# Routed blocks of a mixture of experts taken two at a time: both gathers of a pair together, loads and scatters of the last pair behind them

## The chip, the cores and the metric

The kernel runs on one core of one Trainium2 chip. The metric is device time in microseconds (us) for one execution of the whole program, as the median of several runs. Lower is better.

## The reference

Two transformer blocks run one after the other on 512 tokens of width 1024. The second ends in a mixture of 64 experts, and that is the part the change touches:

```python
def expert_block(args):
    toks, ws, e = args
    xb = u_pad[toks]                                    # gather up to 128 token rows
    hid = jax.nn.silu(xb @ we_gate[e]) * (xb @ we_up[e])   # 1024 -> 256, twice
    return (hid @ we_down[e]) * ws[:, None]             # 256 -> 1024
y_slots = lax.map(expert_block, (...))
routed = jax.ops.segment_sum(y_slots, slot_tok, num_segments=N + 1)[:N]   # scatter-add
return routed + shared
```

Each token goes to 8 experts, so 4096 rows are spread over the experts. All is float32.

## The kernel before

The program is written engine by engine, with an order set by hand and explicit semaphores; nothing reorders it. The first 1570 us or so are the first block, the second block's mixer, the router and the shared expert. Then comes the routed stage, a loop over 48 blocks of 128 row slots. A block is two halves of 64 slots, and each half belongs to one expert; the halves are processed side by side on TensorE, in "lanes". Even blocks (p = 0) use lanes 0 and 1, odd blocks (p = 1) lanes 2 and 3. A lane holds the weights of one expert (`moe["gu"]` for gate and up, `moe["dn"]` for down) and keeps them as long as its halves stay with that expert. There is one copy for each lane, so new weights can only come in when the block that used the old ones is through.

What each engine does for a block b of parity p:

- GpSimd (`gather`, `load_down`, `scatter`, `weights`) issues, in this order, the gather of the rows of a later block into `moe["X"][:, p]`, two indirect loads of down weights (a lane that keeps its expert loads nothing), the scatter-add of a finished block's result `moe["y"][:, p]` to memory, and a copy of the routing weights. A scatter waits for the landing of the scatter before it (`y_added`).
- SyncE (`load`) runs over the list of weight changes: a gate load of 1 MB, then an up load of 1 MB. Each waits for the one of its kind before it to land, and for its lane to be free.
- TensorE: `block_up` (32 matmul instructions, 64 in the trace, into banks 2 and 3), `block_transposes` of the next block's rows in two halves of four (banks 0 and 1), `hidden_transposes` (two, banks 4 and 7), `block_down` (8 instructions, 16 in the trace, banks 5 and 6).
- ScalarE: `block_rows` copies the transposed rows out of banks 0 and 1, `block_gate` applies silu to bank 2.
- VectorE: `block_hidden` multiplies gate and up, `block_hidden_T` copies the transposed product, `block_out` scales the result into `moe["y"]`.

TensorE's order for one block was: up of b, first half of the transposes of b+1, hidden transposes of b, second half of the transposes of b+1, down of b. After the last block the two halves of the sum are read back, normed and stored.

Of the kernel before, what the change touches and what calls it, by code (L numbers as in the profile page):

```python
# [11 lines left out]
TT = T // P  # L12
# [59 lines left out]
def two_blocks(nc, A, out_T, u_rows, y_rows):  # L72
# [7 lines left out]
    with ctx:  # L80
# [232 lines left out]
        LAST_PICK = moe["dn"][:, 0, D:D + T].rearrange("p (t n) -> p t n", n=P)  # L313
        LAST_INV = sq[:, :, 0:P]
# [423 lines left out]
        def _(pool_eng):  # L738
# [125 lines left out]
            def scatter(b, p, added):  # L864
                pool_eng.tensor_copy(rows_out[p][:, :], moe["out"][:, bass.ds(b, 1)]).then_inc(S("rows_back"), 1)
                pool_eng.wait_ge(S("rows_back"), b + 1)
# [27 lines left out]
            pool_eng.wait_ge(S("sh_gu"), TT)  # L894
            for p in range(2):
                gather(p, p)
                weights(p, p)
# [7 lines left out]
            load_down(2, 0, 5)  # L905
            scatter(0, 0, 1)
            weights(2, 0)
# [11 lines left out]
            load_down(pairs_but_one * 2 + 1, 1, pairs_but_one * 4 + 2)  # L919
            scatter(pairs_but_one * 2 + (-1), 1, pairs)  # L920
            weights(pairs_but_one * 2 + 1, 1)
# [8 lines left out]
        def _(pe):  # L930
# [737 lines left out]
            def block_up(b, p):  # L1668
# [12 lines left out]
            def down_free(b, loaded, value):  # L1681
                pe.wait_ge(S(loaded), value)
                for half in range(2):
                    pe.wait_ge(S("y_copied"), b * 2 + (2 * TT + half - 1))

            def hidden_transposes(b, p):
                for f in range(2):
# [4 lines left out]
            def block_down(b, p):  # L1692
                for k in range(2):
                    pe.wait_ge(S("hT_done"), b * 2 + (k + 1))
                    for half in range(2):
                        for c in range(2):
                            at = k * D + 512 * half
                            ins = nc.tensor.matmul(rows_of(banks[5 + half], c), columns_of(moe["hidT"][:, p, :], k, c),  # L1698
# [17 lines left out]
            for half in range(2):  # L1716
                block_transposes(0, 0, 1, half)
            block(0, 0, 1, "we_down_in", 32)
            block(1, 1, 2, "we_down_in", 64)
# [5 lines left out]
            block(pairs_but_one * 2, 0, pairs, "down_loaded0", pairs_but_one * 32)  # L1725
            block_up(pairs_but_one * 2 + 1, 1)
# [1413 lines left out]
```

## Time and profile before

| what | value |
|---|---|
| median of 3 runs | 2192.92 us (2190.19 to 2194.17) |
| the profiled execution | 2191.2 us, its span 2189.3 us |
| TensorE busy, share of the span | 2128.5 us, 97% |
| VectorE, ScalarE, GpSimd | 55%, 33%, 38% |
| mean granted TensorE clock | 0.992 |

The span runs from the first to the last recorded instruction; the 1.9 us around it are start and end of the program. Matmuls are pipelined and their ends are modelled, so that a TensorE that reads as always busy may still be waiting a little between groups: the starts of instructions tell more than the busy share.

### The profile page before, as it was taken

The page shows a single profiled execution, that of the slowest core. Times are in us where ns is not written, and L with a number is a line of the kernel's source. Part 1 is how long each engine was busy: PE and PEld are TensorE (multiplying, and loading weights), DVE is VectorE, ACT ScalarE, POOL GpSimd, SP SyncE. Part 2 cuts the span into 40 slices and gives each one's busy share as a digit, 9 for nine tenths or more (in the row PEclk, how much of TensorE's full clock was granted, in tenths as well). Part 3 has the DMA queues.
Part 4 walks back from the last instruction along what each step waited for, and adds up shares of the span by engine and source line. Part 5 has one row for each costly group of instructions (what it writes and reads, how often), then busy time and mean ns, then how long its engine had stood idle before and what let it go on. Part 6 is the DMA issues. An engine that isn't in the chain of part 4 may idle for free.

```text
span 2189.3 us, 31516 instructions
## 1 busy us (share of the span) xinstructions
PE 2128.5 (97%) x11788; PEld 1525.1 (70%) x11789; DVE 1213.6 (55%) x1893; ACT 716.8 (33%) x1118; POOL 841.6 (38%) x600
## 2 busy tenths in 40 slices
PE   6999899999989999999999999999999999999998
PEld 5877667788868777777777778876655555555555
DVE  6566755889982448599999685246521212121213
ACT  5335754333341324344444346223111111111112
POOL 4331123434443324334334356532144444444443
PEclk9999999999999999999999999999999999999999
DMA  5230222454633322333333312331778899899886
GB/s 167 77 97 30 68 78 79 166 179 154 210 144 126 106 60 79 106 101 101 106 97 103 96 63 94 137 101 78 294 230 296 291 341 311 320 341 342 319 296 200
DMA packets 172462, 360.37 MB, mean 165 GB/s; under 512 B 18807, under 2 KB 108023, under 8 KB 153421
## 3 DMA queue, kind: packets, MB, share of 16 engines
q1 hardware_dynamic: 136880, 256.81, 33.5%
q0 software_dynamic: 28336, 85.91, 12.6%
q10 hardware_dynamic: 7148, 16.33, 2.2%
q8 instruction: 64, 1.05, 0.2%
q14 instruction: 34, 0.27, 0.0%
HBM read 391.73 MB, written 33.11 MB: 194 GB/s over the span
## 4 chain that ended last, share of the span: by engine, by line
PE 86%; DMA 5%; DVE 3%; ACT 3%; POOL 2%; issue 1%; SPq 1%; ACTq 0%; DVEq 0%; POOLq 0%
PE bank L943 25%; PE bank L1677 14%; PE bank L1365 12%; PE bank L1698 7%; PE bank L1264 5%; PE bank L1444 3%; DMA arena<-in_we_gate 2%; PE bank L1656 2%; PE bank L1079 1%; PE bank L1451 1%; PE bank L1529 1%; DMA arena<-in_w_up 1%; PE bank L952 1%; PE bank L1114 1%; PE bank L960 1%
## 5 line engine op out<-in xcount | busy, mean ns | idle before, releaser
L1677 PE MATMUL bank<-arena,hn 128*64 128x256 f32 x3072 | 343.2, 382 | 6.6 <-DMA arena<-in_we_gate 4.6
L1677 PEld LDWEIGHTS bank<-arena,hn 128*64 128x64 f32 x3072 | 224.3, 138 | 137.8 <-issue 32.0
L822 POOL TENSOR_TENSOR w_low_flat<-arena,in_high 128x1024 fp32r<-128x1024 f32 x71 | 184.4, 2619 | 278.4 <-ACT in_high L2018 278.3
L2973 DVE TENSOR_TENSOR inv<-inv,bank 128x128 f32<-128x128 f32 x96 | 23.3, 284 | 318.2 <-PE bank L1677 318.2
L1698 PE MATMUL bank<-arena 128*64 128x512 f32 x768 | 175.4, 598 | 0.3 <-DVE arena L2979 0.3
L789 POOL TENSOR_TENSOR w_low<-arena,w_high 128x2048 fp32r<-128x2048 f32 x22 | 104.2, 4736 | 158.9 <-ACT w_high L1940 158.9
L2987 DVE SCALAR_TENSOR_TENSOR sq<-bank,arena 128x512 f32<-128x512 f32 x96 | 72.1, 751 | 148.6 <-PE bank L1698 146.8
L1365 PE MATMUL bank<-in_x,in_high 128*128 128x512 f32 x384 | 154.2, 402 | 0.0
L1365 PE MATMUL bank<-in_x,w_low_flat 128*128 128x512 f32 x384 | 151.0, 393 | 0.0
L1365 PE MATMUL bank<-x_low,in_high 128*128 128x512 f32 x384 | 150.7, 393 | 0.0
L943 PE MATMUL bank<-x_high,w_high 128*128 128x512 f32 x336 | 133.4, 397 | 1.1 <-POOL w_low L789 1.1
L943 PE MATMUL bank<-x_high,w_low 128*128 128x512 f32 x336 | 132.3, 394 | 0.0
L943 PE MATMUL bank<-x_low,w_high 128*128 128x512 f32 x336 | 132.3, 394 | 0.0
L2305 ACT ACTIVATE inv<-bank 128x256 f32<-128x256 f32 x48 | 18.4, 384 | 315.3 <-PE bank L1677 315.3
L2300 ACT ACTIVATE hn<-bank 128x512 f32<-128x512 f32 x96 | 57.3, 598 | 189.2 <-PE bank L1656 189.2
L871 POOL DMA_INDIRECT y_halves<-sq,rows_out x47 | 76.2, 1621 | 107.0 <-DMA y_halves<-sq,rows_out 61.5
L880 POOL DMA_INDIRECT arena<-in_we_down,arena x92 | 93.0, 1011 | 56.2 <-POOL arena L876 39.7
L1698 PEld LDWEIGHTS bank<-arena 128*64 128x64 f32 x768 | 51.1, 136 | 90.4 <-issue 82.5
L2529 DVE SCALAR_TENSOR_TENSOR arena<-arena,small 128x512 f32<-128x512 f32 x84 | 97.1, 1156 | 3.0
L2417 DVE RECIPROCAL inv<-inv 128x512 f32<-128x512 f32 x20 | 67.0, 3352 | 53.7 <-ACT inv L1755 53.7
L757 POOL TENSOR_TENSOR w_low<-arena,z_w_high 128x2048 fp32r<-128x2048 f32 (+2 forms) x12 | 61.8, 5151 | 89.5 <-ACT z_w_high L1765 89.5
L1365 PEld LDWEIGHTS bank<-in_x,w_low_flat 128*128 128x128 f32 x384 | 72.1, 188 | 17.0
(507 smaller groups left out, 4909.8 us busy)
## 6 DMA issues: line engine op xcount, KB each, us to landing
arena<-in_we_gate SPq DMA_DIRECT2D x49, 1024.0 KB, 8.1
arena<-in_we_up SPq DMA_DIRECT2D x49, 1024.0 KB, 9.1
arena<-in_w_in SPq DMA_DIRECT2D x38, 1024.0 KB, 5.4
arena<-in_w_ada SPq DMA_DIRECT2D x12, 2048.0 KB, 8.0
arena<-in_w_up SPq DMA_DIRECT2D x22, 1024.0 KB, 11.3
arena<-in_w_in SPq DMA_DIRECT2D x17, 512.0 KB, 5.3
arena<-in_w_out SPq DMA_DIRECT2D x4, 2048.0 KB, 8.7
arena<-in_w_down SPq DMA_DIRECT2D x4, 2048.0 KB, 9.5
```

Of the source, the lines that this page charges most:

```text
L789: pool_eng.tensor_tensor(up_low(pair), w, up_high(pair).bitcast(f32), ALU.subtract)\
L822: pool_eng.tensor_tensor(in2_tile(j, "low"), in2_tile(j, "whole"), in2_tile(j, "high").bitcast(f32), ALU.subtract).then_inc(S("w_low"), 1)
L871: pool_eng.indirect_dma_start(y_rows, bass.IndirectOffsetOnAxis(rows_out[p][:, :], 0), moe["y"][:, p, :], None, bounds_check=2 * Y_ROWS - ...
L880: pool_eng.indirect_dma_start(moe["dn"][:, 2 * p + c, :], None, A["we_down"].rearrange("e (p k) n -> (e p) (k n)", k=2), bass.IndirectOffs ...
L943: ins = nc.tensor.matmul(out, w, x, start=k == 0 and n == 0, stop=k == KD - 1 and n == 2)
L1264: ins = nc.tensor.matmul(banks[DOWN_BANK[t]][:, :], w, x, start=k == HID_ORDER[0] and n == 0, stop=k == HID_ORDER[-1] and n == 2)
L1365: ins = nc.tensor.matmul(banks[i % 2][:, :], w[:, k, :], x, start=k == 0 and n == 0, stop=k == KD - 1 and n == 2)
L1677: ins = nc.tensor.matmul(rows_of(banks[2 + part][:, 0:FE], c), columns_of(moe["xT"][:, p, :], k, c), moe["gu"][:, 2 * p + c, at:at + FE], ...
L1698: ins = nc.tensor.matmul(rows_of(banks[5 + half], c), columns_of(moe["hidT"][:, p, :], k, c), moe["dn"][:, 2 * p + c, at:at + 512], start= ...
L2417: nc.vector.reciprocal(inv[:, j % 2, :], inv[:, j % 2, :]).then_inc(S("qk_inv"), 1)
L2529: ins = nc.vector.scalar_tensor_tensor(out, w[:, k, :], C_ACT[:, k:k + 1], out, ALU.mult, ALU.add)
L2987: nc.vector.scalar_tensor_tensor(moe["y"][:, p, 512 * half:512 * half + 512], banks[5 + half][:, :], moe["wcol"][:, p:p + 1], moe["g2"][:, ...
```

## The change

Blocks go in pairs on all engines. TensorE does up of b and of b+1 back to back, then the transposes of b+2 and b+3 with the hidden transposes of b and b+1 between their halves, then down of b and of b+1. So that the two blocks of a pair don't share accumulators, down of the odd block moves from banks 5 and 6 to banks 3 and 1, which up and the transposes also use, with new waits for them. GpSimd issues both gathers of a pair, then load, scatter and weights of one block and of the other. ScalarE and VectorE follow the same order. The first pair and the last pair are written out by hand.

```diff
+        DOWN_BANKS = ((5, 6), (3, 1))
...
-            with pool_eng.Fori(2, pairs) as i:
-                pool_eng.wait_ge(S("moe_tr"), i * 4 + (-2))
-                gather(i * 2, 0, i * 4 + (-2))
-                load_down(i * 2 + (-1), 1, i * 4 + (-1))
-                scatter(i * 2 + (-3), 1, i)
-                weights(i * 2 + (-1), 1)
-                pool_eng.wait_ge(S("moe_tr"), i * 4)
-                gather(i * 2 + 1, 1, i * 4)
-                load_down(i * 2, 0, i * 4 + 1)
-                scatter(i * 2 + (-2), 0, i)
-                weights(i * 2, 0)
...
+            with pool_eng.Fori(1, pairs_but_one) as i:
+                for p in range(2):
+                    pool_eng.wait_ge(S("moe_tr"), i * 4 + (2 * p + 2))
+                    gather(i * 2 + (p + 2), p, i * 4 + (p + 1))
+                for p in range(2):
+                    load_down(i * 2 + p, p, i * 4 + (p + 3))
+                    scatter(i * 2 + (p - 2), p, i + p)
+                    weights(i * 2 + p, p)
...
+                if p == 1:
+                    pe.wait_ge(S("xT_done"), b * 2 + (half - 1))
+                elif half == 1:
+                    pe.wait_ge(S("y_copied"), b * 2 + (2 * TT - 4))
...
+                    if p == 0 and part == 1:
+                        pe.wait_ge(S("y_copied"), b * 2 + (2 * TT - 1))
+                    if p == 1:
+                        pe.wait_ge(*((S("gate_through"), b + 2) if part == 0 else (S("moe_hid"), b * 2)))
...
-            def block(b, p, gathers, loaded, value):
-
-                block_up(b, p)
-                block_transposes(b + 1, 1 - p, gathers, 0)
-                hidden_transposes(b, p)
-                down_free(b, loaded, value)
-                block_transposes(b + 1, 1 - p, gathers, 1)
-                block_down(b, p)
...
+            def pair_rest(b, gathers, loaded, values):
+
+                block_transposes(b + 2, 0, gathers, 0)
+                hidden_transposes(b, 0)
+                block_transposes(b + 2, 0, gathers, 1)
+                block_transposes(b + 3, 1, gathers, 0)
+                hidden_transposes(b + 1, 1)
+                block_transposes(b + 3, 1, gathers, 1)
+                block_down(b, 0, loaded[0], values[0])
+                block_down(b + 1, 1, loaded[1], values[1], b * 2 + 8)
+
+            for p in range(2):
+                for half in range(2):
+                    block_transposes(p, p, 1, half)
+                block_up(p, p)
+            pair_rest(0, 2, ("we_down_in", "we_down_in"), (32, 64))
             with pe.Fori(1, pairs_but_one) as i:
 
-
-                for p in range(2):
-                    block(i * 2 + p, p, i + (p + 1), f"down_loaded{p}", i * 32)
...
+                block_up(i * 2, 0)
+                block_up(i * 2 + 1, 1)
+                pair_rest(i * 2, i + 2, ("down_loaded0", "down_loaded1"), (i * 32, i * 32))
+            for p in range(2):
+                block_up(pairs_but_one * 2 + p, p)
+                hidden_transposes(pairs_but_one * 2 + p, p)
+                block_down(pairs_but_one * 2 + p, p, f"down_loaded{p}", pairs_but_one * 32)
```

On TensorE, in the loop of the routed stage, one block before the change was up (weights in `arena`, rows in `hn`), four transposes, two hidden transposes (`inv`), four transposes and down:

```order
L1677 MATMUL bank<-arena,hn 64x256 x32
L1653 ISA
L1656 MATMUL bank<-shp,hn 128x128 x4
L1688 REGISTER_ALU
L1689 MATMUL bank<-shp,inv 128x128 x2
L1684 REGISTER_ALU x2
L1656 MATMUL bank<-shp,hn 128x128 x4
L1698 MATMUL bank<-arena 64x512 x8
```

The same place of the changed kernel, from the second up of a pair to the end of the transposes:

```order
L1682 MATMUL bank<-arena,hn 64x256 x32
L1650 ISA
L1657 MATMUL bank<-shp,hn 128x128 x4
L1690 REGISTER_ALU
L1691 MATMUL bank<-shp,inv 128x128 x2
L1654 ISA
L1657 MATMUL bank<-shp,hn 128x128 x4
L1652 ISA
L1657 MATMUL bank<-shp,hn 128x128 x4
L1690 REGISTER_ALU
L1691 MATMUL bank<-shp,inv 128x128 x2
L1657 MATMUL bank<-shp,hn 128x128 x4
```

The other up stands ahead of these rows and both downs behind them: what stood between one up and its down now stands once for two.

On GpSimd, half of the loop's body before the change (one block: a gather into `hn`, two down loads from `in_we_down`, a scatter to `y_halves`):

```order
L858 COPY rows_in<-arena 128x1
L861 DMA hn<-u_rows,rows_in 128x1024
L876 ISA
L876 COPY arena<-arena 128x2
L877 REGISTER_ALU
L880 DMA arena<-in_we_down,arena 128x2048 x2
L865 ISA
L865 COPY rows_out<-arena 128x1
L866 REGISTER_ALU
L867 ISA
L869 REGISTER_ALU
L871 DMA y_halves<-sq,rows_out 1024x1024
```

The same place of the changed kernel, the first rows of the loop's body:

```order
L859 COPY rows_in<-arena 128x1
L860 REGISTER_ALU
L862 DMA hn<-u_rows,rows_in 128x1024
L909 REGISTER_ALU
L859 ISA
L859 COPY rows_in<-arena 128x1
L862 DMA hn<-u_rows,rows_in 128x1024
L876 REGISTER_ALU
L877 ISA
L877 COPY arena<-arena 128x2
L878 REGISTER_ALU
L881 DMA arena<-in_we_down,arena 128x2048 x2
```

The second gather has moved ahead of the first block's down loads; the first block's scatter, and loads and scatter of the second block, follow in the old order among themselves.

## Rows read from the trace of the kernel before

**Rows 1.** The page, its head.

```profile
span 2189.3 us, 31516 instructions
```

**Rows 2.** The page: the costliest group.

```profile
L1677 PE MATMUL bank<-arena,hn 128*64 128x256 f32 x3072 | 343.2, 382 | 6.6 <-DMA arena<-in_we_gate 4.6
```

**Rows 3.** Windows of the routed stage: busy us by engine, granted clock, DMA share, GB/s.

```profile
1603.00:1747.00 144.00, 144.00 (x1082) 81.12 (x1080) 29.44 (x72) 18.96 (x36) 65.48 (x96) 1.00 0.88 302
1747.00:1800.00 53.00, 50.96 (x368) 29.23 (x366) 10.66 (x25) 6.33 (x12) 20.43 (x31) 0.97 0.90 341
```

**Rows 4.** The chain that ended last, in order of time: start, us, what.

```profile
1603.47 6.91 PE bank L1677 x64
...
1747.89 6.93 PE bank L1677 x64
```

**Rows 5.** Timeline of one block, TensorE, ScalarE, VectorE: start, us, engine, line, tiles.

```profile
1944.29 7.08 PE L1677 MATMUL bank<-arena,hn 128*64 128x256 f32 x64
...
1951.29 0.66 PE L1656 MATMUL bank<-shp,hn 128*128 128x128 f32 x4
...
1951.82 0.52 PE L1689 MATMUL bank<-shp,inv 128*128 128x128 f32 x2
...
1951.98 0.60 ACT L2300 ACTIVATE hn<-bank 128x512 f32<-128x512 f32 x1 [3.65 <-PE bank L1656]
...
1952.30 0.65 PE L1656 MATMUL bank<-shp,hn 128*128 128x128 f32 x4
1952.88 3.65 PE L1698 MATMUL bank<-arena 128*64 128x512 f32 x16
...
1955.80 1.54 DVE L2987 SCALAR_TENSOR_TENSOR sq<-bank,arena 128x512 f32<-128x512 f32 x2 [3.12 <-PE bank L1698]
...
1956.37 7.08 PE L1677 MATMUL bank<-arena,hn 128*64 128x256 f32 x64
```

**Rows 6.** Timeline of the start of the routed stage, TensorE and ScalarE.

```profile
1576.32 1.04 PE L1656 MATMUL bank<-shp,hn 128*128 128x128 f32 x8
...
1587.37 0.60 PE L1656 MATMUL bank<-shp,hn 128*128 128x128 f32 x4
...
1588.01 0.60 ACT L2300 ACTIVATE hn<-bank 128x512 f32<-128x512 f32 x1 [0.24 <-PE bank L1656]
```

**Rows 7.** Timeline around block 17: SyncE's gate loads, TensorE's up.

```profile
1747.72 7.08 PE L1677 MATMUL bank<-arena,hn 128*64 128x256 f32 x64
...
1752.01 0.35 SPq L678 DMA_DIRECT2D arena<-in_we_gate  x1
...
1758.99 0.34 SPq L678 DMA_DIRECT2D arena<-in_we_gate  x1
...
1767.10 0.35 SPq L678 DMA_DIRECT2D arena<-in_we_gate  x1
...
1776.94 0.34 SPq L678 DMA_DIRECT2D arena<-in_we_gate  x1
...
1786.09 8.81 PE L1677 MATMUL bank<-arena,hn 128*64 128x256 f32 x64 [2.04 <-DMA arena<-in_we_gate]
1786.20 0.35 SPq L678 DMA_DIRECT2D arena<-in_we_gate  x1
```

**Rows 8.** Timeline of TensorE around block 41.

```profile
2079.42 8.81 PE L1677 MATMUL bank<-arena,hn 128*64 128x256 f32 x64 [2.53 <-DMA arena<-in_we_gate]
```

**Rows 9.** The line of the scatter, 45 instructions from 1600 to 2150 us.

```profile
DMA to landing us min/median/max: 6.1/10.4/16.5
```

**Rows 10.** Timeline: GpSimd after one down, and the last blocks.

```profile
1944.66 0.19 POOL L876 COPY arena<-arena 128x2 uint32 x1 [1.40 <-PE bank L1698]
...
1949.30 1.63 POOL L871 DMA_INDIRECT y_halves<-sq,rows_out  x1 [1.04 <-issue]
...
2141.25 7.08 PE L1677 MATMUL bank<-arena,hn 128*64 128x256 f32 x64
...
2155.18 1.59 POOL L871 DMA_INDIRECT y_halves<-sq,rows_out  x1 [6.84 <-DVE sq L2987]
```

More of the change, by code:

```diff
@@ L894, in _ @@
             pool_eng.wait_ge(S("sh_gu"), TT)
+            pool_eng.memset(rows_out[0][:, :], 0).then_inc(S("rows_back"), 1)
             for p in range(2):
@@ L1679, in block_up @@
                     ins.then_inc(S(("moe_gate", "up_through")[part]), 1)
[L1681 to L1684, printed above, removed]
             def hidden_transposes(b, p):
+                if p == 1:
+                    pe.wait_ge(S("hT_done"), b * 2)
                 for f in range(2):
@@ L1695, in block_down @@
                     for half in range(2):
+                        if k == 0 and half == 1 and copied is not None:
+                            pe.wait_ge(S("xT_done"), copied)
                         for c in range(2):
                             at = k * D + 512 * half
-                            ins = nc.tensor.matmul(rows_of(banks[5 + half], c), columns_of(moe["hidT"][:, p, :], k, c),
+                            ins = nc.tensor.matmul(rows_of(banks[DOWN_BANKS[p][half]], c), columns_of(moe["hidT"][:, p, :], k, c),
                                                    moe["dn"][:, 2 * p + c, at:at + 512], start=k == 0, stop=k == 1)
@@ L1706, in _ @@
             pairs = pairs_but_one + 1
-            def block(b, p, gathers, loaded, value):
-                block_up(b, p)
-                block_transposes(b + 1, 1 - p, gathers, 0)
-                hidden_transposes(b, p)
-                down_free(b, loaded, value)
-                block_transposes(b + 1, 1 - p, gathers, 1)
-                block_down(b, p)
[L1716 to L1719, printed above, removed]
-            with pe.Fori(1, pairs_but_one) as i:
-                for p in range(2):
-                    block(i * 2 + p, p, i + (p + 1), f"down_loaded{p}", i * 32)
-            block(pairs_but_one * 2, 0, pairs, "down_loaded0", pairs_but_one * 32)
-            block_up(pairs_but_one * 2 + 1, 1)
-            hidden_transposes(pairs_but_one * 2 + 1, 1)
-            down_free(pairs_but_one * 2 + 1, "down_loaded1", pairs_but_one * 32)
-            block_down(pairs_but_one * 2 + 1, 1)
+            def pair_rest(b, gathers, loaded, values):
[12 more added lines that the diff above has]
+            pair_rest(0, 2, ("we_down_in", "we_down_in"), (32, 64))
+            with pe.Fori(1, pairs_but_one) as i:
+                block_up(i * 2, 0)
+                block_up(i * 2 + 1, 1)
+                pair_rest(i * 2, i + 2, ("down_loaded0", "down_loaded1"), (i * 32, i * 32))
+            for p in range(2):
+                block_up(pairs_but_one * 2 + p, p)
+                hidden_transposes(pairs_but_one * 2 + p, p)
+                block_down(pairs_but_one * 2 + p, p, f"down_loaded{p}", pairs_but_one * 32)
             pe.wait_ge(S("vector_made"), VECTOR_MADE["last_pick"])
@@ L2310, in _ @@
             pairs = pairs_but_one + 1
-            block_rows(0, 0)
-            block_gate(0, 0)
-            block_rows(1, 1)
-            with act.Fori(1, pairs) as i:
-                for b, p in ((i * 2 + (-1), 1), (i * 2, 0)):
-                    block_gate(b, p)
-                    block_rows(b + 1, 1 - p)
-            block_gate(pairs_but_one * 2 + 1, 1)
+            for p in range(2):
+                block_rows(p, p)
+                block_gate(p, p)
+            for p in range(2):
+                block_rows(2 + p, p)
+            with act.Fori(1, pairs_but_one) as i:
+                for p in range(2):
+                    block_gate(i * 2 + p, p)
+                for p in range(2):
+                    block_rows(i * 2 + (2 + p), p)
+            for p in range(2):
+                block_gate(pairs_but_one * 2 + p, p)
             nc.scalar.activation(RECIP[:, 0:TT], EPS_COLUMN.to_broadcast([P, TT]), ACT.Sqrt)
@@ L2986, in block_out @@
                     dve.wait_ge(S(("moe_y", "down_through")[half]), b + (1 + 2 * half))
-                    nc.vector.scalar_tensor_tensor(moe["y"][:, p, 512 * half:512 * half + 512], banks[5 + half][:, :],
+                    nc.vector.scalar_tensor_tensor(moe["y"][:, p, 512 * half:512 * half + 512], banks[DOWN_BANKS[p][half]][:, :],
                                                    moe["wcol"][:, p:p + 1], moe["g2"][:, 512 * half:512 * half + 512],
@@ L2997, in _ @@
             pairs = pairs_but_one + 1
-            block_hidden(0, 0)
-            block_hidden_T(0, 0)
-            block_out(0, 0, 1)
-            with dve.Fori(1, pairs) as i:
-                for b, p, added in ((i * 2 + (-1), 1, i), (i * 2, 0, i + 1)):
-                    block_hidden(b, p)
-                    block_hidden_T(b, p)
-                    block_out(b, p, added)
+            with dve.Fori(0, pairs_but_one) as i:
+                for p in range(2):
+                    block_hidden(i * 2 + p, p)
+                for p in range(2):
+                    block_hidden_T(i * 2 + p, p)
+                for p in range(2):
+                    block_out(i * 2 + p, p, i + 1)
+            block_hidden(pairs_but_one * 2, 0)
+            block_hidden_T(pairs_but_one * 2, 0)
+            block_out(pairs_but_one * 2, 0, pairs)
             dve.wait_ge(S("w_known"), pairs_but_one * 2 + 3)
```

14 lines of the change are left out of this document (6 added, 8 removed).

## The prediction, made before the changed kernel ran

> **What bounds the kernel now.** I read the page first, then TensorE's waits by stage, the windows and one block of the timeline. The span is 2189.3 us [rows 1]; the table gives TensorE 97% of it, and the windows show the routed stage fuller still: 144.00 of 144 us busy at a granted clock of 1.00, while the DMA engines stand at 0.88 [rows 3]. Six pairs of blocks take 1747.89 − 1603.47 = 144.42 us, or 24.07 a pair [rows 4]. So TensorE's own instructions set the pace. What one pair is made of is read from the starts [rows 5]: up 7.00 (1944.29 to 1951.29), four transposes 0.53, two hidden transposes 0.48, four transposes 0.58, down 3.49 (1952.88 to 1956.37); twice that is 24.16. The up group's 3072 matmuls are 48 blocks of 64, and 4.6 us of its idle time is put down to gate loads [rows 2].
>
> TensorE is stopped twice only: 2.04 us ahead of up of block 17 and 2.53 ahead of up of block 41, both by a gate load [rows 7, 8], 4.57 together. The up behind each reads 8.81 instead of 7.08, in a window with a granted clock of 0.97 [rows 3, 7, 8], so a stop costs another 1.7. Those places are where four lanes change expert within a pair: the gate loads form a chain, each waiting for the one before, with links of 6.98, 8.11, 9.84 and 9.26 us [rows 7].
>
> **The change, part by part.** *TensorE in the loop.* The same matmuls are issued; only their neighbours change. What can get shorter is the middle: transposes and hidden transposes take 1.59 a block now, 3.18 a pair, in ten instructions each, that is 0.16 an instruction. Eight transposes in one row took 1.04 [rows 6], 0.13 each; twenty by 0.13 are 2.60. Two ups back to back take 6.91 (first start to last end, [rows 4]) + 7.00, two downs 2 × 3.49. Sum 13.91 + 2.60 + 6.98 = 23.49. The middle is still six groups with semaphores between, so I take 23.6. Upper bound, if every group costs what it does now (four of 0.53, two of 0.48): 13.91 + 3.08 + 6.98 = 23.97. Lower bound 23.49. Gain 24.07 − 23.6 = 0.47 a pair, over 22 pairs (the first and last of 24 are apart): **−10.3** (−2.2 to −12.8).
>
> *The hand-off of banks 0 and 1.* Both blocks' transposes now go through the same two banks within 2.7 us, so ScalarE must have emptied a bank before its second use. Its copy starts 0.69 after the transposes do and takes 0.60 (1951.29, 1951.98, [rows 5]): the bank is free 1.29 after the start. Its next use comes after 0.53 (bank 0), about 0.3 (hidden) and 0.53 (bank 1), at 1.37: 0.08 to spare. I put 0.02 on each of 44 hand-offs, **+1.0**; with a lateness of 0.1 it is +4.4, with none 0.
>
> The Trainium skill, "Perfetto Trace Analysis", section "Matmuls", advises that independent groups rotate through different PSUM banks, so that one is emptied under the next; here four groups share two banks. Taken at its worst, with nothing of the copy hidden, TensorE would stand 1.29 − 0.53 = 0.76 at each of 44 hand-offs, +33.4, and the kernel would be slower; the rows speak against that much, because other groups stand between two uses. It is a rival below.
>
> *The down banks.* Odd downs go to banks 3 and 1. Down waits for the last copy out of bank 1, which has all of the even down, 3.49, to finish in. Up of the next pair needs bank 3 only in its second half, 3.5 after its start; VectorE empties two banks in 1.54 and starts 0.57 ahead of the next up (1955.80, 1956.37, [rows 5]), so bank 3 is free in time. Nothing, while VectorE isn't kept waiting for `moe["y"]`; without that cover rival D's price.
>
> *First pair.* The transposes of block 1 stand behind up of block 0 with nothing to cover ScalarE: the second half starts 0.53 behind the first, its copy 1588.01 − 1587.37 = 0.64 behind that, and the copy lasts 0.60 [rows 6], about 1.8 in all. Then up 7.0, the middle 2.7 (two groups fewer hidden), two downs 6.98: 25.5 against 24.07, **+1.5**.
>
> *Tail.* Before, up of block 46 starts at 2141.25 and its scatter is issued at 2155.18, 13.93 later [rows 10]. Now three scatters queue on each other. Block 44's follows its down, which ends 3.49 ahead of the last pair's start, by 0.37 (1944.29 to 1944.66) + 4.64 (to 1949.30) [rows 10]: 1.5 behind that start. It lands after 6.1 [rows 9], 45's is issued 1.0 later and lands 6.1 later, and 46's follows 1.0 after: 15.7. **+1.8** (up to +4 if a landing takes longer).
>
> *Gate loads.* The loads themselves don't move, but their due time does. The first of the four is issued 1752.01 − 1747.72 = 4.29 behind the start of up of block 14 [rows 7], when that up's gate half is through. Up of block 17 was due three blocks after that start, at 36.1, and waited 2.04. Now it is due a pair and one up later: 23.6 + 6.9 = 30.5, so the chain has 26.2 instead of 31.8. Its four links took 34.2. They were stretched by what GpSimd's queue moved beside them: a gather, two down loads and a scatter for every 12 us. Bunched, they lie otherwise. With the issue times of [rows 10] carried to the new order, an estimate, both gathers are issued some 8 to 5 us ahead of that start, the down loads and the first scatter between 3 us ahead and 5 behind, the second scatter about 8.5 behind, and the next gathers at 17: from 9 to 17 GpSimd issues nothing. I take three links at the quiet 6.98 and one at 9.3: 30.3, a wait of 4.1, at both places: 8.2 − 4.57 = **+3.6**. Bounds: four quiet links, 28.0, wait 1.8, −1.0; an unchanged 34.2, wait 8.0, +11.4. The two clock dips stay.
>
> The Trainium skill, "DMA: Bandwidth & Descriptors", section "Queues, rings and completion order", says that each DMA engine goes round-robin between the queues it has work for. By that rule alone a link always shared by two would take twice 6.98, 14.0; the longest in the rows is 9.84, so sharing lasted for a part of it only. If moving GpSimd's queue took all sharing away the chain would be the 28.0 above.
>
> *GpSimd's order.* Gathers go a whole pair ahead: they wait for transposes that ran before the two ups, and have some 14 us to land. The odd block's down load stands behind one scatter issue of 1.63; its down is over 17 us off. Neither costs anything unless the scatter chain holds the queue (a rival). ScalarE and VectorE have the same work and are 33% and 55% busy; nothing.
>
> **Sum.** −10.3 + 1.0 + 1.5 + 1.8 + 3.6 = −2.4. On the profiled execution, 2191.2, that is 2188.8; the median of the runs is 1.7 above it, so **2190.5**.
>
> **The rivals.** *A: the gate chain keeps its 34.2* (other side). The chip's loads are bounded by total traffic, 0.90 in that window [rows 3], not by the order on GpSimd; for it speaks that the bytes are the same in less time. Two waits of 8.0: sum −2.4 + 7.8 = +5.4, **2198.3**. It decides from a chain of about 31.5 (wait 5.3), where the sum is zero. Against it: the first link, at 6.98, was quiet.
>
> *B: the waits stay as they are.* The chain shrinks to 28.5 as its due time does: −2.4 − 3.6 = −6.0, **2186.9**. For it: GpSimd's quiet stretch lies where the third and fourth link go.
>
> *C: the middle doesn't get shorter.* If groups keep 0.53 and 0.48, the loop gives 2.2 rather than 10.3: +5.7, **2198.6**; with hand-offs 0.1 late as well, 2202.0. At the page's worst, with the copies fully exposed, 2190.5 + 32.4 = 2222.9.
>
> *D: the scatters hold VectorE.* Both results of a pair now wait for each other: the second scatter is out 1.5 + s1 + 0.84 + s2 after the pair starts, and up needs bank 3 emptied at about 26. That fails where the two landings exceed 23.7; two medians are 20.8, median and longest 26.9 [rows 9]. With 3.0 late in two pairs at each of the two bursts, +12: **2202.5**. GpSimd's loads of the next pair stand behind that scatter and would be late with it.
>
> **How the numbers follow.** Forecast 0.40, A 0.15, B 0.25, C 0.08 and 0.04 for its worst, D 0.08. A fifth of a per cent, 4.4 us, is about what a measurement of this kernel tells from no change: under 2188.5 is faster, over 2197.3 slower. Faster: most of B and the low edge of the forecast, 0.30. Slower: A, C and D, with a little left inside the bound for A and a part of D's size unknown, 0.28. Same: 0.42. The range takes in B with a lower bound on the loop (2184.5) and A and C (2200.5), and leaves out D and C's worst; the forecast's own is 2187 to 2194.
>
> **What the profile will show.** Right: pair starts 23.5 to 23.7 apart outside the bursts; waits for `in_we_gate` of 3 to 5 us at blocks 17 and 41 with an up of 8.8 behind each, and nothing else on TensorE's list of waits; gate issues 7 to 9 us apart there; the first pair 25 to 26 long. Wrong: pairs at 24 (C); gate issues 8 to 10 apart and waits of 8 (A); waits for VectorE's copies or for down weights on TensorE (D), which would say that the order on GpSimd, not on TensorE, decides the time.

## The result, and the profile after

The changed kernel takes 2205.74 us in the median of 9 runs, the kernel before 2192.92 in as many on the same chip. The ratio worked out from all these runs is 1.0048, 95% interval 1.0034 to 1.0062; that of the two medians, 1.0058, lies inside it. The changed kernel is slower, by 7 to 14 us; 2190.5 was forecast. The profiled execution took 2200.7, 9.5 above that of before and 5 under its own median. So what follows accounts for 9.5 us; what a typical run loses beyond that no trace here shows.

Timeline of the changed kernel, the starts of up (x128 is a pair, x64 one block):

```profile
1579.64 7.13 PE L1682 MATMUL bank<-arena,hn 128*64 128x256 f32 x64 [0.74 <-ACT hn L2307]
...
1605.15 13.98 PE L1682 MATMUL bank<-arena,hn 128*64 128x256 f32 x128
1628.57 13.98 PE L1682 MATMUL bank<-arena,hn 128*64 128x256 f32 x128
...
1675.40 13.98 PE L1682 MATMUL bank<-arena,hn 128*64 128x256 f32 x128
1700.92 13.98 PE L1682 MATMUL bank<-arena,hn 128*64 128x256 f32 x128
...
1747.76 13.98 PE L1682 MATMUL bank<-arena,hn 128*64 128x256 f32 x128
1771.17 7.08 PE L1682 MATMUL bank<-arena,hn 128*64 128x256 f32 x64
1785.19 9.29 PE L1682 MATMUL bank<-arena,hn 128*64 128x256 f32 x64 [6.94 <-DMA arena<-in_we_gate]
1803.91 13.98 PE L1682 MATMUL bank<-arena,hn 128*64 128x256 f32 x128
...
2080.94 9.89 PE L1682 MATMUL bank<-arena,hn 128*64 128x256 f32 x64 [7.25 <-DMA arena<-in_we_gate]
...
2147.10 7.08 PE L1682 MATMUL bank<-arena,hn 128*64 128x256 f32 x64
```

An undisturbed pair is 1628.57 − 1605.15 = 23.42 against 24.07 [rows 4]. Where the next start is further off, TensorE stood or ran at its lower clock: 25.52 from 1675.40, 32.74 from 1771.17. What the 22 pairs of the loop have over 23.42 each, summed over such starts, is called **stops** from here on: 26.8 us, against 8.5 over 24.07 before.

The waits of TensorE in the routed stage (us in total, times, longest):

```profile
PE bank L1682 <- DMA arena<-in_we_gate: 15.1, 3, 7.3
PE bank L1753 <- DVE sq L3040: 6.3, 1, 6.3
PE bank L1703 <- DMA arena<-in_we_down,arena: 2.9, 3, 1.9
PE bank L1682 <- ACT hn L2307: 1.5, 2, 0.7
PE bank L1657 <- DMA hn<-u_rows,rows_in: 1.4, 1, 1.4
PE bank L1682 <- DMA arena<-in_we_up: 1.1, 1, 1.1
```

Gate weights are waited for 15.1 us against 4.6 [rows 2], and down weights and up weights now stop TensorE too. The 1.4 for a gather are nothing new: they stand ahead of the first pair, with one of the two waits of 0.7 for ScalarE, and there the kernel before waited 2.1 for ScalarE alone.

The middle of a quiet pair (timeline, TensorE):

```profile
1961.86 0.66 PE L1657 MATMUL bank<-shp,hn 128*128 128x128 f32 x4
1962.35 0.38 PE L1691 MATMUL bank<-shp,inv 128*128 128x128 f32 x2
1962.57 1.29 PE L1657 MATMUL bank<-shp,hn 128*128 128x128 f32 x8
1963.69 0.38 PE L1691 MATMUL bank<-shp,inv 128*128 128x128 f32 x2
1963.91 0.60 PE L1657 MATMUL bank<-shp,hn 128*128 128x128 f32 x4
1964.44 7.09 PE L1703 MATMUL bank<-arena 128*64 128x512 f32 x32
```

It lasts 1964.44 − 1961.86 = 2.58. The hidden transposes take 0.22 from start to start, where they took 0.48 [rows 5]: they no longer come right behind the up whose product VectorE must first make. The eight transposes from 1962.57 take 1.12 to the next start, and some of that is a wait. The last four of them go through bank 0 again, which ScalarE's first copy must have emptied (timeline, ScalarE's first copy and TensorE from the fifth of the eight on):

```profile
1962.55 0.60 ACT L2307 ACTIVATE hn<-bank 128x512 f32<-128x512 f32 x1 [3.65 <-PE bank L1657]
1963.20 0.66 PE L1657 MATMUL bank<-shp,hn 128*128 128x128 f32 x4
```

The copy ends at 1963.15 and the fifth transpose starts 0.05 later, and so it does in all 22 pairs. It starts 0.31 behind the fourth, where one follows another by 0.11 elsewhere in the row: 0.20 a pair, 4.3 us over the loop.

The gate loads of the first burst (timeline, SyncE; the fifth issue is the landing of the fourth load):

```profile
1752.05 0.34 SPq L679 DMA_DIRECT2D arena<-in_we_gate  x1
1759.25 0.34 SPq L679 DMA_DIRECT2D arena<-in_we_gate  x1
1767.24 0.34 SPq L679 DMA_DIRECT2D arena<-in_we_gate  x1
1774.96 0.34 SPq L679 DMA_DIRECT2D arena<-in_we_gate  x1
1785.22 0.35 SPq L679 DMA_DIRECT2D arena<-in_we_gate  x1
```

Windows of a quiet stretch and of the first burst (columns as in [rows 3]):

```profile
1605.00:1675.00 70.00, 69.90 (x542) 40.32 (x540) 14.60 (x37) 9.46 (x18) 32.27 (x49) 1.00 0.83 266
1771.00:1804.00 33.00, 26.02 (x184) 14.54 (x182) 5.21 (x13) 3.15 (x6) 11.09 (x17) 0.90 0.90 343
```

The DMA queues over that chain of loads, 1752 to 1785 us (packets, MB, share of the 16 engines' time; q1 carries SyncE's loads, q0 GpSimd's transfers):

```profile
q1 hardware_dynamic: 1035, 7.56, 59.6%
q0 software_dynamic: 1282, 3.96, 40.4%
```

Together they fill the DMA engines. In the kernel before the shares from 1752 to 1786 were 55.0% and 43.5%.

And the last scatters (timeline, GpSimd):

```profile
2149.70 1.62 POOL L872 DMA_INDIRECT y_halves<-sq,rows_out  x1 [1.03 <-issue]
2156.11 1.63 POOL L872 DMA_INDIRECT y_halves<-sq,rows_out  x1 [1.04 <-issue]
2163.57 1.59 POOL L872 DMA_INDIRECT y_halves<-sq,rows_out  x1 [5.41 <-DMA y_halves<-sq,rows_out]
```

**The account** of the two profiled executions, in us: pace of the loop 22 × (23.42 − 24.07) = −14.3; stops 26.8 − 8.5 = +18.3, of which +11.2 stand in the two pairs that were stopped before (19.5 against 8.3) and +7.1 in four others; first pair 25.51 − 23.88 = +1.6; from up of block 46 to VectorE's last instruction 47.6 − 43.5 = +4.1; ahead of the stage +0.2. That is +9.9, and the spans differ by 9.5 (2198.8 − 2189.3); the last 0.4 come back behind that instruction.

### The profile page after: what moved, and what is told of

Read it like the earlier page. It is cut to its first block, busy times and chain, and to the rows that moved or that the text cites. A ratio compares the mean times of both kernels' runs of the same rounds, so it can differ in the third digit from the quotient of the medians.

```text
span 2198.8 us, 31610 instructions
## 1 busy us (share of the span) xinstructions
PE 2116.9 (96%) x11788; PEld 1524.2 (69%) x11789; DVE 1213.6 (55%) x1893; ACT 716.4 (33%) x1118; POOL 839.2 (38%) x601
## 4 chain that ended last, share of the span: by engine, by line
PE 79%; DMA 10%; DVE 3%; ACT 3%; POOL 2%; issue 2%; SPq 0%; POOLq 0%; ACTq 0%; DVEq 0%
PE bank L940 25%; PE bank L1362 12%; PE bank L1682 10%; PE bank L1261 5%; PE bank L1703 5%; DMA arena<-in_we_gate 3%; PE bank L1441 3%; DMA arena<-in_we_down,arena 2%; DMA y_halves<-sq,rows_out 2%; PE bank L1657 2%; PE bank L1076 2%; PE bank L1448 1%; DMA arena<-in_we_up 1%; PE bank L1526 1%; DMA arena<-in_w_up 1%
## 5 line engine op out<-in xcount | busy, mean ns | idle before, releaser
L1682 PE MATMUL bank<-arena,hn 128*64 128x256 f32 x3072 | 342.1, 383 | 18.6 <-DMA arena<-in_we_gate 15.1
L2540 DVE SCALAR_TENSOR_TENSOR arena<-arena,small 128x512 f32<-128x512 f32 x84 | 101.7, 1210 | 3.0
```

The costliest lines, as they stand in the source:

```text
L1682: ins = nc.tensor.matmul(rows_of(banks[2 + part][:, 0:FE], c), columns_of(moe["xT"][:, p, :], k, c), moe["gu"][:, 2 * p + c, at:at + FE], ...
L2540: ins = nc.vector.scalar_tensor_tensor(out, w[:, k, :], C_ACT[:, k:k + 1], out, ALU.mult, ALU.add)
```

## The experiments

Three questions: what makes the gate chain long, what made the stops, and can the quicker middle be had without them? Each run has a median, of 2 to 12 executions, beside that of the kernel before on its chip (2193.3 to 2194.4). Pace, stops and chain are worked out from the starts of up and of the gate issues in its trace, as above; the chain is that of the first burst, the place around block 17 where four lanes change expert. It has four links, each from one gate issue to the next. An up is due when TensorE would start it if nothing stopped it.

| kernel | median | ratio to before (95%) | pace | stops | chain |
|---|---|---|---|---|---|
| before | 2192.9 | | 24.07 | 8.5 | 34.2 |
| changed | 2205.7 | 1.0034–1.0062 | 23.42 | 26.8 | 33.2 |
| e1 GpSimd interleaved | 2220.6 | 1.0108–1.0141 | 23.42 | 43.8 | 34.5 |
| e2 changed, GpSimd's rows cut | 2172.1 | 0.9880–0.9917 | 23.42 | 0.0 | 3 links 16.4 |
| e3 before, GpSimd's rows cut | 2182.5 | 0.9928–0.9963 | 24.07 | 0.1 | 3 links 18.0 |
| e4 down between the ups | 2207.1 | 1.0042–1.0069 | 23.49 | 34.1 | 34.4 |
| e5 the same, gathers first | 2201.2 | 1.0023–1.0047 | 23.42 | 31.6 | 37.8 |
| e6 changed, scatters cut | 2174.6 | 0.9892–0.9932 | 23.42 | 5.9 | 27.4 |
| e7 changed, down loads cut | 2190.3 | 0.9964–0.9990 | 23.42 | 14.6 | 30.7 |
| e8 e5 with the old first pair | 2197.7 | 0.9999–1.0025 | 23.42 | 32.6 | 34.8 |
| e9 changed, scatters write | 2190.1 | 0.9964–0.9998 | 23.42 | 18.3 | 31.8 |
| e10 changed, two sums | 2203.0 | 1.0016–1.0046 | 23.42 | 28.0 | 33.9 |
| e11 before, fewer transposes | 2186.3 | 0.9955–0.9981 | 23.63 | 9.9 | 34.7 |
| e12 before, odd up sooner | 2217.1 | 1.0083–1.0110 | 24.67 | 15.4 | 33.7 |
| e13 before, hidden ones last | 2200.2 | 1.0022–1.0050 | 24.33 | 7.9 | 35.0 |
| e14 before, hidden ones later | 2188.2 | 0.9971–0.9991 | 23.73 | 14.4 | 34.4 |

Stops are those of one execution each, so differences of a few us between them carry little.

### GpSimd's order

e1 puts GpSimd's old order back inside the changed kernel's pair:

```diff
                 for p in range(2):
                     pool_eng.wait_ge(S("moe_tr"), i * 4 + (2 * p + 2))
-                    gather(i * 2 + (p + 2), p, i * 4 + (p + 1))
-                for p in range(2):
-                    load_down(i * 2 + p, p, i * 4 + (p + 3))
+                    gather(i * 2 + (p + 2), p, i * 4 + (2 * p + 1))
+                    load_down(i * 2 + p, p, i * 4 + (2 * p + 2))
```

> The changed kernel with GpSimd's old order inside the pair: gather, down loads, scatter of one block, then of the other. Theory A (due time: the second up of a pair now stands ahead of the first's down, some 5 us sooner, and the gate chain keeps its length because the bytes set it): gate waits of about 7 us at blocks 17 and 41 stay, chain 32 to 34 us, and the time stays within 3 us of the changed kernel, 2203 to 2209. Theory B (bunching on GpSimd lengthens the chain and delays the loads): the waits fall to 4 or less, the small waits for down loads and gathers go, and the time falls by 8 or more, to under 2198.

It is 15 us slower than the changed kernel, which neither theory gave. Its waits on TensorE:

```profile
PE bank L1681 <- DMA arena<-in_we_gate: 16.9, 2, 8.6
PE bank L1656 <- DMA hn<-u_rows,rows_in: 11.3, 5, 4.4
```

The gate waits stay, as theory A has it, and gathers behind a scatter that waits for another come late five times. So the bunching of the gathers is not what costs: TensorE's new order needs it.

### What the gate chain shares the DMA engines with

e2 cuts every row that GpSimd moves from 1024 (down: 2048) elements to 64, with the same instructions and waits:

```diff
-  pool_eng.indirect_dma_start(moe["X"][:, p, :], None, u_rows[0:T, :], ...
+  pool_eng.indirect_dma_start(moe["X"][:, p, 0:64], None, u_rows[0:T, :].rearrange("t (a f) -> (t a) f", f=64), ...
```

> The changed kernel with GpSimd's gathers, down loads and scatters of the routed stage cut to 64 elements a row, so that the gate and up loads have the DMA engines nearly to themselves (this leaves out most of the data that the routed stage computes on). Theory A: the chain's four links fall to 7.0 each, 28, the waits at blocks 17 and 41 to about 2, every other wait goes, pairs stay at 23.42; the routed loop loses about 20 of its 26.7 us of stops. If the chain stays near 33, traffic was not its cause.

> The kernel before with the same cut of GpSimd's transfers to 64 elements a row (most of the routed stage's data is left out). Theory A: no stops at all, since a chain of 28 is under the 31.8 that it has; pairs stay at 24.07; 8 us less than the kernel before in the loop and some us less in the tail. Beside it the changed kernel with the same cut should then be faster by about 10 us: 14.3 of the loop less 1.6 of the first pair less two stops of 2. Theory C (the pairing itself is dearer on TensorE): it stays slower.

Gate issues of e2 in the same burst:

```profile
1756.70 0.35 SPq L679 DMA_DIRECT2D arena<-in_we_gate  x1
1762.62 0.34 SPq L679 DMA_DIRECT2D arena<-in_we_gate  x1
1767.77 0.35 SPq L679 DMA_DIRECT2D arena<-in_we_gate  x1
1773.12 0.34 SPq L679 DMA_DIRECT2D arena<-in_we_gate  x1
```

Links of 5.92, 5.15 and 5.35, not the 7.0 expected; four would be about 21.9 (an estimate from their mean; the fourth itself runs until its lane is free, 23.42 behind the first issue, and so shows no transfer), under the 26.0 that the changed kernel has (30.3 less the 4.3 of the first issue), so there is no stop at all. The link of 6.98 [rows 7] that passed for quiet was a shared one. With this traffic gone the changed kernel is 10.4 us faster than the one before (2172.1, 2182.5), about the 10 that were expected, and its 22 pairs by 14.4 (515.2, 529.6): the work on TensorE did get cheaper, and what it gained is lost beside the transfers.

e6 and e7 make the same cut to one kind of transfer:

> The changed kernel with the scatters cut to 64 elements a row, gathers and down loads whole (most of the scattered sum is left out). Scatter-adds are about 48 MB of 360 moved but each packet takes twice a gather's. If the chain is lengthened by all of GpSimd's traffic in proportion to its time, a burst holds three scatters of some 2.6 us: links fall by 5 to 7 us in total, to 26 to 28, and the gate waits to 0 to 2; if it is the scatters' landing that holds GpSimd's queue, the down and gather waits vanish as well.

> The changed kernel with the down loads cut to 64 elements a row, gathers and scatters whole (the down product then runs mostly on what lies in the buffer). A burst of four new experts moves 4 MB of down weights, some 10 us of all engines, but only half before the fourth gate link ends: the chain falls by 4 to 6 us, to 27 to 29, gate waits to 1 to 3, and total stops in the loop from 26.7 to under 10. The sum of what this run and the run with narrow scatters take off the chain should be near the 11 us that all three together take off.

Up of block 17 in e6, in the burst:

```profile
1777.97 3.67 PE L1682 MATMUL bank<-arena,hn 128*64 128x256 f32 x32 [1.14 <-DMA arena<-in_we_gate]
```

Scatters take 5.8 off the chain, downs 2.5, and 3.0 of the 11.3 that all three kinds take off (an estimate, from the 21.9) are left for the gathers, if the three add up; no run cuts the gathers alone. For scatters the expectation held (wait 1.1), for downs it was too high (waits of 4.5 and 5.5 stay). Without scatters 5.9 us of stops are left of 26.8, and the end of the kernel is 7.3 us shorter (40.3). In e6 and in e7 the stops in pairs other than the two of the bursts are gone.

Two runs tell whether a scatter costs by its time on the DMA engines or by GpSimd's wait for its landing. e9 drops `compute_op=ALU.add`; e10 gives odd blocks a sum of their own, which it leaves out of the result, so that a scatter waits for the landing of the one two before it:

```diff
+                pool_eng.wait_ge(S(f"y_added{p}"), added * 16)
                 pool_eng.tensor_copy(rows_out[p][:, :], ...
...
-                pool_eng.wait_ge(S(f"y_added{1 - p}"), added * 16)
...
-                pool_eng.indirect_dma_start(y_rows, bass.IndirectOffsetOnAxis(...
+                pool_eng.indirect_dma_start((y_rows, y_other)[p], bass.IndirectOffsetOnAxis(...
```

> The changed kernel with each scatter writing its rows instead of adding them (the sum over a token's experts is left out); same rows, same order, same waits. Theory T (time of the DMA engines: every us of GpSimd's transfers that falls in the chain's stretch lengthens the chain by about one): a scatter-add holds an engine twice as long for a packet as a gather does, so three scatters in the stretch give back some 4 us; gate waits of about 3, time 8 to 12 us under the changed kernel. Theory L (the wait for the landing of the scatter before it holds GpSimd's queue): landings shorten by 1 to 2 us only, and the time by under 4.

> The changed kernel with the odd blocks' scatters adding into a memory of their own, so that a scatter no longer waits for the one before it to land, only for the one two before (the odd blocks' part is left out of the final sum). The bytes are the same. Theory T: gate waits of about 7 stay at blocks 17 and 41, and the time of the loop stays within 4 us of the changed kernel; only the tail may gain. Theory L: gather and down waits go, gate waits fall to 4 or less, 8 us or more off the loop.

Groups of scatters on GpSimd from 1600 to 2150 us, the changed kernel and then e10 (count, busy, mean ns, idle before and its releasers):

```profile
L872 POOL DMA_INDIRECT y_halves<-sq,rows_out x45 | 72.9, 1621 | 126.7 <-DMA y_halves<-sq,rows_out 101.8 <-DVE sq L2998 21.9 <-issue 3.1
```

```profile
L873 POOL DMA_INDIRECT y_other<-sq,rows_out x22 | 35.7, 1621 | 21.1 <-POOL rows_out L868 18.0 <-issue 3.1
L873 POOL DMA_INDIRECT y_halves<-sq,rows_out x22 | 35.7, 1621 | 21.0 <-DVE sq L3000 18.2 <-POOL rows_out L868 1.9 <-PE bank L1705 1.0
```

In e10 the 101.8 us that GpSimd waited for landings are gone, also ahead of the copy that the wait now precedes (0.2 us idle), and stops (28.0), chain (33.9) and time stay. Theory L falls; a wait of over 100 us on an engine cost nothing in the loop. In e9, with the landing wait kept, stops fall to 18.3 (8.5 less), the tail by 8.0 (47.6 to 39.6) and the time by 15.6. Its chain fell by 1.4 only, and its gate waits of up to 6.5 stay, where 3 were expected; theory T's sign holds, its size for the chain does not, and 5.3 of the 8.5 are in the other pairs.

### When the odd up is due

In the changed kernel up of block 17 is due 23.42 + 6.91 = 30.3 us after up of block 14 starts, before it was 36.1. e4 and e5 move the odd block's down between the two ups of the next pair, on banks 5 and 6, so that it is due at 33.8; e4 with GpSimd's old order, e5 with the changed one:

```diff
-                block_up(i * 2, 0)
-                block_up(i * 2 + 1, 1)
-                pair_rest(i * 2, i + 2, ...)
+                block_up(i * 2, 0)
+                block_down(i * 2 + (-1), 1, *odd)
+                block_up(i * 2 + 1, 1)
+                pair_middle(i * 2, gathers)
+                block_down(i * 2, 0, *even)
```

> The changed kernel with the odd block's down put between the two ups of the next pair (banks 5 and 6 again for both), and GpSimd in the old order. TensorE's work in a pair is the same, but the second up is due 3.5 us later. Theory A: the stops at blocks 17 and 41 fall by about 3.5 each, to 3 to 4, pairs stay at 23.42 to 23.5, the tail is that of the kernel before, and the time falls by 8 to 16 against the changed kernel, to 2190 to 2198. Theory B: as in the run with GpSimd's old order alone, no further fall.

> The odd down between the two ups, as in the run before, but GpSimd in the changed kernel's order: both gathers first. Theory A' (two things cost: the second up's earlier due time, and gathers that stand behind a scatter which waits for the scatter before it): the gate waits stay at 4 to 4.5 as with the down between, the gather waits (14.5 us in six places) fall to 2 or less, and the time falls by 10 to 14 against that run, to 2193 to 2197, about the kernel before. Theory B' (with the pair merged on TensorE some wait of GpSimd's traffic always takes the gain): gather or down waits of 8 us or more in total come back elsewhere and the time stays at 2203 or over.

Waits on TensorE in e4:

```profile
PE bank L1654 <- DMA hn<-u_rows,rows_in: 14.5, 6, 6.0
PE bank L1677 <- DMA arena<-in_we_gate: 8.8, 2, 4.5
```

and in e5:

```profile
PE bank L1678 <- DMA arena<-in_we_gate: 12.7, 2, 7.3
PE bank L1699 <- DMA arena<-in_we_down,arena: 6.2, 2, 5.6
```

In e4 the gate waits fall to 4.3 and 4.5, a little over the 3 to 4 expected, and gather waits of 14.5 eat it up. In e5 the gathers are in time, but the chain grows to 37.8 and down weights come late: nearer to theory B' than to A'. e8, which writes the first pair in the old order, is the best of this line:

> The run with gathers first, and the first pair written as before the change: down of block 0 ahead of up of block 1, so that ScalarE's copy of block 1's rows lies under it. Expected: the start of up of block 2 comes 1.4 to 1.8 us sooner after up of block 0 than in the run without this, and the time is 1 to 2 us lower, 2192 to 2196; no effect if the burst's transfers take it back.

Its first pair takes 21.6 against 22.1 in e5, 0.5 and not 1.4 less; it is 3.5 us faster in the median, more than that explains, and no better than the kernel before.

e11 gives the kernel before a faster TensorE and leaves its order alone: it leaves out two of a block's eight transposes. e12 gives it the earlier due time and no faster TensorE; of e12 the second cut shows what it comes to on TensorE, and VectorE's order follows:

```diff
-                for q in range(4):
+                for q in range(4 - 2 * half):
```

```diff
                 block_transposes(b + 1, 1, gathers, 1)
+                block_up(b + 1, 1)
                 down_free(b, loaded[0], values[0])
                 block_down(b, 0)
-                block_up(b + 1, 1)
```

> The kernel before, its order untouched, with two of the four transposes of each second half left out (a quarter of the rows stays untransposed), so that TensorE's pair falls by about 0.52, from 24.07 to 23.55, nearly the changed kernel's 23.42. If the earlier due time of the second up is what costs (theory D), the kernel gains most of 23 x 0.52 = 12: 8 to 11 us. If the faster pace alone runs into the DMA engines (theory P), the stops grow and it gains under 5.

> The kernel before with the odd block's up put ahead of the even block's down, and nothing merged: transposes, hidden transposes and GpSimd's order as before, banks as before. TensorE has the same work at 24.07 a pair, and up of block 17 is due 3.5 us sooner. Theory D: the gate waits rise from 2.0 and 2.5 to 5 to 6 each, with a longer clock dip behind them, and the time rises by 6 to 10 us. Theory P: since the pace is unchanged, the chain gives way and the time stays within 3 us of the kernel before.

Two of the odd ups of e12, a quiet one and that of block 17:

```profile
1766.61 7.13 PE L1677 MATMUL bank<-arena,hn 128*64 128x256 f32 x64 [0.69 <-ACT hn L2310]
...
1795.31 9.40 PE L1677 MATMUL bank<-arena,hn 128*64 128x256 f32 x64 [4.72 <-DMA arena<-in_we_gate]
```

e11 keeps its gain, a little under what was expected: 7.3 in the median, of a pace worth 22 × 0.44 = 9.7, with stops of +1.4. e12 is spoiled in part: an up right behind the transposes of its own rows stands 0.69 for ScalarE's copy in every pair, so its pairs are 0.60 longer. Of the 23.5 us that it loses 13.2 are that, 2.6 the first pair, and 6.9 stops, which rise from 8.5 to 15.4. Up of block 17 is due 33.9 after up of block 14 there, 2.2 sooner than before, and waits 4.72 − 0.69 = 4.0 instead of 2.0. Theory D holds in these two runs: the gate wait grows with the earlier due time, nearly us for us, and the faster pace costs little.

### A version that beats both

If the due time costs, the quicker middle must come without it. e13 and e14 keep the kernel before and move its hidden transposes behind eight, or six, of the eight transposes (the cut is that of e14; `some` picks which of a half are issued and is `range(4)` by default):

```diff
                 block_transposes(b + 1, 1 - p, gathers, 0)
+                block_transposes(b + 1, 1 - p, gathers, 1, range(2))
                 hidden_transposes(b, p)
                 down_free(b, loaded, value)
-                block_transposes(b + 1, 1 - p, gathers, 1)
+                block_transposes(b + 1, 1 - p, gathers, 1, range(2, 4))
```

> The kernel before, order of ups and downs untouched, with the hidden transposes behind all eight transposes instead of between their halves, so that VectorE's product is there when they come. Nothing is left out. Theory D (the due time of the second up costs, not the pace): the middle falls from 1.59 to about 1.45, since down must now wait for VectorE's copy of the hidden transposes; pairs at 23.8, stops in the loop within 2 us of the 8.5 that it has, time 4 to 6 us under the kernel before, 2188 to 2190. Theory P (any faster pace runs into the DMA engines): stops grow by 5 or more and the time stays.

> The same with the hidden transposes behind six of the eight transposes, two of them left to cover VectorE's copy. Theory D: the middle falls to about 1.30, pairs to 23.5, close to the changed kernel's 23.42, with each up due less than 1 us sooner than before; stops in the loop 9 to 11, time 9 to 12 us under the kernel before, 2182 to 2185, faster than both. Theory P: stops of 15 or more and a time of 2190 or over.

The middle of one block in e13:

```profile
1638.20 1.09 PE L1656 MATMUL bank<-shp,hn 128*128 128x128 f32 x8
1639.13 0.38 PE L1690 MATMUL bank<-shp,inv 128*128 128x128 f32 x2
1639.88 3.65 PE L1699 MATMUL bank<-arena 128*64 128x512 f32 x16 [0.36 <-DVE arena L2980]
```

and in e14:

```profile
1659.43 0.87 PE L1656 MATMUL bank<-shp,hn 128*128 128x128 f32 x6
1660.14 0.38 PE L1690 MATMUL bank<-shp,inv 128*128 128x128 f32 x2
1660.44 0.44 PE L1656 MATMUL bank<-shp,hn 128*128 128x128 f32 x2
1660.81 1.51 PE L1699 MATMUL bank<-arena 128*64 128x512 f32 x6
```

e13 missed: down waits 0.36 in each of 48 blocks for VectorE's copy, with nothing left to cover it, and the middle is 1.68 where 1.59 stood. In e14 two transposes cover the copy, and the middle is 1660.81 − 1659.43 = 1.38. It takes 2188.2 us, 5.0 less than the kernel before beside it (2193.3) and 17.5 less than the changed one, beside which the kernel before took 2192.9. Less than expected: pairs of 23.73 instead of 23.5, and stops of 14.4 in its profile instead of 9 to 11. Between theories D and P it leaves some room for P.

## Why the prediction was wrong

**The loop on TensorE** was put at 23.6 a pair and −10.3; it is 23.42 and −14.3, below even the lower bound of 23.49. That the twenty transposes take 2.58, where 2.60 was worked out, is luck: two errors cancel. The 0.13 an instruction was too much, since the 1.04 for eight [rows 6] holds the last one's end; from start to start eight take 0.93 in e13. And the hand-off of banks 0 and 1, put at +1.0, cost about 4.3: nothing at bank 1, and 0.20 in each of 22 pairs at bank 0. Bank 0 is free 1.29 after its first transposes start, as worked out (1961.86 to 1963.15), but the groups ahead of its next use had become shorter, 1.15 instead of 1.37 (an estimate from the 1.34 measured less the 0.20). Rival C, a middle that gets no shorter, is not there. The Trainium skill, "Perfetto Trace Analysis", section "Matmuls", asks that independent groups rotate through different PSUM banks, so that the copy out of one is hidden under the next group. The trace agrees where four groups share two banks: most of the copy was hidden, and 0.20 of it was not.

**The first pair** was right: 25.5 forecast, 25.51 measured.

**The tail** was mis-sized: +1.8 forecast, +4.1 measured. Only the last of the three scatters waited for a landing (5.41); the second came in GpSimd's own order, behind two down loads. The first is issued 2.6 after the last pair's start (2149.70 − 2147.10), not 1.5, the third leaves 7.46 behind the second, and 16.5 after that start, not 15.7; before it was 13.93 [rows 10]. So 2.5 of the 4.1 stand ahead of the last scatter's issue and 1.6 behind it.

**The step that failed is the gate loads.** "I take three links at the quiet 6.98 and one at 9.3" gave a chain of 30.3 and a wait of 4.1. The links are 7.20, 7.99, 7.72 and 10.26, 33.2 in all, and the waits 6.94 and 7.25. GpSimd issues as foretold in that stretch (nothing between 1756 and 1764), but a queue that issues nothing is not quiet: from 1757.8 to 1764.2 its transfers from before still had 47.3% of the DMA engines' time. Rival A, the chain that keeps its length, was the right mechanism; it had a chance of 0.15. Its wait of 8.0 was a little high, and it took the clock dip behind the wait as unchanged. Here the longer stop came with a longer dip: up takes 9.29 and 9.89 behind it instead of 8.81, with a granted clock of 0.90 from 1771 to 1804.

Over all kernels with whole traffic the chain is 33 to 35 us (37.8 in e5), whatever TensorE does, and the stop is what the chain has over the due time. With GpSimd's traffic lightened or cut it falls to 31.8 (e9), 30.7, 27.4 and about 22. Its own loads take 0.596 × 33 = 19.7 us of the DMA engines' time; in e2, where q1 has 90.2% of the time of three links, that is 14.8, or 19.7 for four (estimates). The rest of the 33.2 is GpSimd's. So what the change does is to shorten the stretch of TensorE's work that lies over a chain of nearly fixed length, by 5.8 us: 5.1 because middle and down of block 16 now stand behind up of block 17 instead of ahead of it (1.59 + 3.49), 0.7 by the pace. The Trainium skill, "DMA: Bandwidth & Descriptors", section "Queues, rings and completion order", has each DMA engine go round-robin between the queues with work. By that rule alone, taken as equal shares of time, a chain that shared all along would double, from 22 to 44 (an estimate); it stands at 33, with GpSimd's queue at 40.4% of the time, and the direction agrees.

**What the forecast did not have at all** are the stops in other pairs, +7.1: 2.1 in pair 4, 2.5 in 12, 1.0 in 14 and 1.5 in 17. In the kernel before none of them has a stop. TensorE waits there for down weights (pairs 4 and 14), for gate and up weights (pair 12) and for VectorE (pair 17). The DMA share of 0.88 [rows 3] was in view and was not weighed as a second bound that stands close behind TensorE's.

Rival D, scatters that hold VectorE, cost 0.9 in one place, in pair 17. In short, the terms on TensorE alone came out better than forecast by 5, the dearer hand-off included, and those of the transfers worse by 17.

What stays open: why the typical run of the changed kernel is 5 us slower than its profiled one (the start of the routed stage alone lies anywhere from 1579 to 1586 us in these traces, which may be part of it), why e5's chain is 37.8, and why e14's stops rise by 6 with due times less than 1 us sooner.

## What to carry to other kernels

When a compute engine reads 97% busy and the DMA engines 0.88, shortening the compute shortens the time that transfers have: work out for each burst when its last load lands and when it is due, and take the links of a chain as shared unless a run without the other traffic shows them quiet. An order that moves a consumer ahead of other work makes its data due sooner by that work's length, in every iteration; here the stops grew by 18.3 us, where the merging gained 14.3. Look for the same gain inside the old order first: moving the hidden transposes gave 5 us at nearly the old due times.

## What the hardware showed that was not expected

A link of the gate chain, a load of 1 MB beside up loads of the same size, takes 5.2 to 5.9 us when GpSimd's rows are cut to 64 elements (e2), and 7.2 to 10.3 beside its whole traffic in the changed kernel.

A scatter that only writes instead of adding took 8 us off the tail of three scatters in a row and the loads behind them. The packets of GpSimd's queue agree: from 1600 to 2150 us its 4 KB packets, those of gathers and scatters, come in two lots in the changed kernel's trace, 3368 of 0.14 to 0.18 us and 3483 of 0.32 to 0.34; in e9, where scatters write, 7111 of 7577 take 0.14 to 0.18 and only 20 are in the second lot.

The up behind a stop took 8.81 us after 2.0 and 2.5, 9.29 after 6.9 and 9.89 after 7.3 (7.08 undisturbed), with a granted clock (1.00 is the upper of its two levels, 0.50 the lower) of 0.81 from 1786 to 1795 in the kernel before, and of 0.77 from 1785 to 1795 and 0.72 from 2081 to 2091 in the changed one. Not every stop brings a dip: in e11 the clock stayed at 1.00 from 1780 to 1795 through a stop of 3.2, and in e13 from 1788 to 1803 through one of 2.5.
